# Where own-key units lie, and when their high parts are made, around the stage of x

## What was changed

An own-key unit (n = 1) goes from before the stage of x to behind it. The pieces of x are fetched one unit earlier, and pieces 3 and 4 both wait for X3. Two new places, MO0 and MO1, lie in the region of the squares (`mov_at`) and hold own-key units 3 and 4 once the sum of squares has been read; X0 joins the ring at query unit 9 in place of own-key unit 5. ScalarE and VectorE make no high or low part of an own-key unit between k = 0 and k = 13; the third and fourth squares are added at k = 8 and 9 instead of 9 and 10, the sum of squares and its root go to TensorE and ScalarE one k-tile later.

```diff
--- before.py
+++ after.py
@@ -55,7 +55,7 @@
 
 
 X_PIECES = ((0, 2), (2, 4), (4, 8), (8, 12), (12, 16))
-X_BEFORE = (9, 11, 12, 13, 14)
+X_BEFORE = (8, 10, 11, 12, 13)
 XN_BEFORE = (None, 3, 12, 22)
 N_Q, N_GATE, N_SV, N_RV, N_WSB, N_WRET, N_WOUT = 16, 56, 8, 16, 8, 16, 16
 N_OWN, N_KT = 8, 8
@@ -63,8 +63,8 @@
 
 
 
-FRONT = [("q", n) for n in range(8)] + [("o", 0), ("o", 1)] + [("s", n) for n in range(N_KT)]
-FRONT += [("o", n) for n in range(2, N_OWN)] + [("k", 0)] + [("q", n) for n in range(8, 12)]
+FRONT = [("q", n) for n in range(8)] + [("o", 0)] + [("s", n) for n in range(N_KT)]
+FRONT += [("o", n) for n in range(1, N_OWN)] + [("k", 0)] + [("q", n) for n in range(8, 12)]
 FRONT += [("k", 1)] + [("q", n) for n in range(12, N_Q)] + [("k", j) for j in range(2, H + 1)]
 assert len(FRONT) == N_Q + N_OWN + N_KT + H + 1 and X_BEFORE[0] < FRONT.index(("s", 0))
 U_K = [FRONT.index(("k", j)) for j in range(H + 1)]
@@ -106,8 +106,8 @@
 
 
 
-(X0, X1, X2, X3, XG0, XG1, XG2, XG3, ZE0, ZZ0, VC0, VC1, OUT0, OUT1, OUT2, QT0, GT0, GT1, HO0, HO1, HO2) = range(RING, RING + 21)
-FIRST_RAW = (1, 2, 3, ZZ0, XG2, XG3, X3, 0, 1, 2, 3, ZZ0, 1, 2, 3, ZZ0, 1, 2)
+(X0, X1, X2, X3, XG0, XG1, XG2, XG3, ZE0, ZZ0, VC0, VC1, OUT0, OUT1, OUT2, QT0, GT0, GT1, HO0, HO1, HO2, MO0, MO1) = range(RING, RING + 23)
+FIRST_RAW = (1, 2, 3, ZZ0, XG2, XG3, X3, 0, 1, 2, 3, ZZ0, 1, 2, 3, ZZ0, 1, 2, 3, MO0, MO1)
 FRONT_HIGH = (VC0, VC1, ZE0)
 MID_HIGH = (VC0, VC1, X1)
 BACK_HIGH = (X1, X3, X1, X3, X1)
@@ -148,7 +148,7 @@
     if u < len(FIRST_RAW):
         return [FIRST_RAW[u]]
     if u < U_K[3]:
-        return [1, 2, 3, X3] + [X0] * (u > U_O[4])
+        return [1, 2, 3, X3] + [X0] * (u > U_Q[8])
     if u == U_K[4]:
         return [2]
     if u < U_K[4]:
@@ -311,6 +311,8 @@
         assert G_GS == 10 * GW and all(n < 44 for n in range(N_GATE) if SLOT[U_GATE + n] == GT0)
 
         place_at |= {HO0 + n: ap_at + n * UNIT for n in range(3)}
+
+        place_at |= {MO0: mov_at, MO1: mov_at + UNIT}
         place_at |= {OUT0 + n: ap_at + 11264 + n * UNIT for n in range(PARTS)}
         RAW = {p: sb(f"RAW{p}", [P, UNIT], place_at[p]) for p in sorted(set(SLOT))}
         LOW = {p: sb(f"LOW{p}", [P, UNIT], place_at[p], F32R) for p in sorted(set(SLOT))}
@@ -429,6 +431,8 @@
                     sp.wait_ge(S["xs_made"], 4)
                 if U_S <= u < U_LATE and SLOT[u] == X0:
                     sp.wait_ge(S["zc_mm"], 1)
+                if SLOT[u] in (MO0, MO1):
+                    sp.wait_ge(S["ssq_all"], 1)
                 if SLOT[u] == QT0:
                     sp.wait_ge(S["z_mm"], H)
                     sp.wait_ge(S["a_made"], KEYT)
@@ -472,7 +476,7 @@
             for u in QUEUE:
                 for c in (c for c in range(len(X_PIECES)) if X_BEFORE[c] == u):
                     part = slice(*X_PIECES[c])
-                    if c == len(X_PIECES) - 1:
+                    if c >= 3:
                         sp.wait_ge(S["w_used"], FIRST_RAW.index(X3) + 1)
                     sp.dma_start(XT[:, part, :], xt[:, part, :]).then_inc(S[f"x_in{c}"], 16)
                 if u == 0:
@@ -722,26 +726,25 @@
             queries(2)
             own_keys(1)
             queries_back(1)
-            own_keys(1)
 
             turned(0)
             for k in range(KT):
                 if k + 1 < KT:
                     turned(k + 1)
                 stick_products(k)
-                if k == 10:
+                if k == 11:
                     pe.wait_ge(S["ssq_made"], 1)
                     for half in range(2):
                         mm = pe.matmul(PS[:, 3 + 4 * half, 0:TH], ONES[:, :], SQ[:, 0, 0, half * TH:(half + 1) * TH],
                                        start=True, stop=True)
                     mm.then_inc(S["ssq_all"], 1)
-                if k == 12:
+                if k == 13:
                     pe.wait_ge(S["r_row"], 1)
                     for c in range(KEYT):
                         mm = pe.matmul(PS[:, 3, c:c + 1], RB[:, c * P:(c + 1) * P], IDENT[:, 0:1], start=True, stop=True)
                     mm.then_inc(S["r_cols_mm"], 1)
             cached_scores()
-            own_keys(6)
+            own_keys(7)
             pe.wait_ge(S["z_cached"], 1)
             keys(0)
             new_keys()
@@ -1036,12 +1039,12 @@
             high_unit(4)
             act.wait_ge(S["own_col"], 1)
             query_rows(0)
-            for u in range(5, 9):
+            for u in range(5, 8):
                 high_unit(u)
+            high_x(0)
+            high_unit(8)
             query_rows(1)
-            high_x(0)
             high_x(1)
-            high_unit(9)
             high_x(2)
             for k in range(KT):
                 turned_high(k)
@@ -1051,8 +1054,7 @@
                     square(X_SQUARE[k])
                 if k == 9:
                     act.dma_start(EARLYT[:, :], early_tab).then_inc(S["early_in"], 16)
-                    high_unit(U_O[2])
-                if k == 11:
+                if k == 12:
                     act.wait_ge(S["ssq_all"], 1)
                     for half in range(2):
                         act.activation(RB[:, half * TH:(half + 1) * TH], PS[:, 3 + 4 * half, 0:TH], ACT.Ln, scale=1.0 / DM,
@@ -1063,10 +1065,13 @@
                     act.wait_ge(S["xl_made"], KT)
                     act.wait_ge(S["xs_made"], 4)
                     act.dma_start(DEC[:, :, :], decay_tab).then_inc(S["decay_in"], 16)
-                    high_unit(U_O[3])
-            for n in range(4, 8):
+                if k == 14:
+                    high_unit(U_O[1])
+                if k == 15:
+                    high_unit(U_O[2])
+            for n in range(3, 8):
                 high_unit(U_O[n])
-                if n == 4:
+                if n == 5:
                     own_keys(0)
             high_unit(U_K[0])
             high_unit(U_Q[8])
@@ -1300,7 +1305,7 @@
             def stick_scores():
 
 
-                dve.wait_ge(S["w_used"], U_S + FIRST_RAW[U_S:].index(ZZ0, 2) + 1)
+                dve.wait_ge(S["w_used"], max(u for u in range(U_GATE) if SLOT[u] == ZZ0) + 1)
                 for c in range(1, KEYT):
                     dve.memset(ZZ[:, c, HG * (KEYT - c):HQ], 0.0)
                 dve.wait_ge(S["zs_mm"], KT)
@@ -1467,12 +1472,11 @@
             low_unit(6)
             queries(0)
             low_unit(7)
-            low_unit(8)
             dve.wait_ge(S["own_made"], 4)
             low_x(0)
+            low_unit(8)
+            queries(1)
             low_x(1)
-            queries(1)
-            low_unit(9)
             low_x(2)
             for k in range(KT):
                 turned_low(k)
@@ -1480,23 +1484,23 @@
                     low_x(block)
                 if k == 6:
                     squares(1)
-                if k in (9, 10):
-                    squares(k - 7)
-                if k == 10:
+                if k in (8, 9):
+                    squares(k - 6)
+                if k == 9:
                     square_sum()
                 if k == 12:
                     spread_bias()
-                if k == 11:
-                    low_unit(U_O[2])
                 if k == 14:
                     root_columns()
-                    low_unit(U_O[3])
+                if k == 15:
+                    low_unit(U_O[1])
             stick_scores()
+            low_unit(U_O[2])
             cached_scores()
             dve.wait_ge(S["early_in"], 16)
             dve.tensor_tensor(COSR[:, :], early("cos"), RB[:, :], ALU.mult)
             dve.tensor_tensor(SINR[:, :], early("sin"), RB[:, :], ALU.mult)
-            for u in U_O[4:8] + U_K[:1] + U_Q[8:10]:
+            for u in U_O[3:8] + U_K[:1] + U_Q[8:10]:
                 low_unit(u)
             new_keys()
             key_rows(0)
@@ -1517,8 +1521,8 @@
             retention_weights(0)
             key_rows(2)
             queries(3)
+            low_unit(U_K[3])
             keep_parts()
-            low_unit(U_K[3])
             retention_weights(1)
             key_rows(3)
             low_unit(U_K[4])
```

## The program it belongs to

```python
xn = rmsnorm(x, norm_gain)                       # x: 512 prompt tokens + 8 per sample, 2048 wide
rq, rk, rv, rg, sq, sk, sv, sg, gr, gs = split(xn @ w_in)
z = einsum("bqhd,bkhd->bhqk", sq, keys) * D_SB ** -0.5 + bias       # stick-breaking scores
mask = k_pos < q_pos
log_keep = where(mask, log_sigmoid(-z), 0)
after = cumsum(log_keep, reverse=True) - log_keep
o_sb = where(mask, exp(log_sigmoid(z) + after), 0) @ vals
S_new, o_ret = retention_chunk(S, rope(rq), rope(rk), rv)
merged = sigmoid(gr) * ((GN(o_ret) * silu(rg)) @ w_ret_proj) + sigmoid(gs) * ((o_sb * silu(sg)) @ w_sb_proj)
h = x + merged @ w_out                           # then a final rmsnorm
```

## Baseline

| | |
|---|---|
| time, median of 3 runs | 796.99 us (794.38 to 800.58) |
| the profiled execution's own time | 795.77 us |
| its span on the slowest core (core 6) | 793.9 us |
| spans of the 8 cores | 772.6 to 793.9 us |
| TensorE busy | 763.2 us, 96% |
| VectorE, ScalarE busy | 501.6 us, 389.0 us |
| granted TensorE clock, core 6 / core 1 | 0.915 / 0.944 |
| DMA | 192.01 MB, mean 242 GB/s |
| chain that ended last | TensorE 85%, DMA 9% |

### Profiler output for the unedited kernel

The page is one execution under the profiler, slowest core; times in us unless marked ns, Lnnn a source line. Parts: engine busy times, 40 slices in busy tenths (PEclk is TensorE's granted clock), DMA queues, the critical chain, the costliest instruction groups (busy, mean ns, idle before and its releaser), DMA issues.

```text
span 793.9 us, 10287 instructions; the slowest of 8 cores (772.6 to 793.9 us)
## 1 busy us (share of the span) xinstructions
PE 763.2 (96%) x4296; PEld 584.5 (74%) x4296; DVE 501.6 (63%) x507; ACT 389.0 (49%) x361; POOL 27.2 (3%) x48
## 2 busy tenths in 40 slices
PE   7989599999999999999999999999999999999996
PEld 5579589588789998656767676778999873466663
DVE  2765243655956458785867675754259964579985
ACT  2645321537300224677477776766236520466664
POOL 1000100000001100000000000110000000000000
PEclk9999868989999999888998899999899999888988
DMA  8997531945513434998758674557786889899991
GB/s 257 330 339 255 179 141 64 317 178 208 212 54 113 154 147 154 316 349 320 261 201 332 242 279 169 211 215 265 272 286 235 303 282 331 279 335 347 344 356 42
DMA packets 28643, 192.01 MB, mean 242 GB/s; under 512 B 3492, under 2 KB 4260, under 8 KB 6236
## 3 DMA queue, kind: packets, MB, share of 16 engines
q1 hardware_dynamic: 26524, 184.86, 66.8%
q0 software_dynamic: 1184, 4.20, 1.6%
q10 hardware_dynamic: 888, 2.29, 0.9%
HBM read 188.97 MB, written 2.36 MB: 241 GB/s over the span
## 4 chain that ended last, share of the span: by engine, by line
PE 85%; DMA 9%; DVE 2%; ACT 2%; issue 1%; SPq 0%; DVEq 0%; ACTq 0%
PE PS L550 12%; PE PS L546 12%; PE PS L547 12%; PE PS L842 9%; DMA RAW<-w_all 9%; PE PS L569 8%; PE PS L573 5%; PE PS L533 4%; PE PS L856 4%; PE PS L616 3%; PE PS L603 3%; PE PS L914 2%; PE PS L918 2%; PE PS L915 2%; PE PS L629 1%; PE PS L803 1%
## 5 line engine op out<-in xcount | busy, mean ns | idle before, releaser
L1246 DVE TENSOR_TENSOR LOW<-RAW,HIGH 128x2048 fp32r<-128x2048 f32 x135 | 307.0, 2289 | 82.9 <-ACT HIGH L991 80.5
L991 ACT ACTIVATE HIGH<-RAW 128x2048 fp32r<-128x2048 f32 x135 | 257.7, 1915 | 189.3 <-DMA RAW<-w_all 78.4
L546 PE MATMUL PS<-HIGH,OWNH 128*72 128x512 f32 x312 | 129.0, 414 | 5.8 <-ACT HIGH L991 5.8
L547 PE MATMUL PS<-HIGH,OWNL 128*72 128x512 f32 x312 | 128.7, 412 | 0.0
L550 PE MATMUL PS<-LOW,OWNH 128*72 128x512 f32 x312 | 90.7, 415 | 1.0 <-DVE LOW L1246 0.9
L546 PEld LDWEIGHTS PS<-HIGH,OWNH 128*72 128x72 f32 x312 | 46.7, 150 | 35.2 <-issue 4.5
L550 PEld LDWEIGHTS PS<-LOW,OWNH 128*72 128x72 f32 x312 | 46.3, 151 | 33.9 <-DVE LOW L1246 6.3
L547 PEld LDWEIGHTS PS<-HIGH,OWNL 128*72 128x72 f32 x312 | 46.9, 150 | 27.6 <-issue 0.8
L569 PE MATMUL PS<-XGH,HIGH 128*128 128x260 f32 x288 | 59.5, 288 | 0.0
L569 PE MATMUL PS<-XGL,HIGH 128*128 128x260 f32 x288 | 58.7, 286 | 0.0
L569 PEld LDWEIGHTS PS<-XGH,HIGH 128*128 128x128 f32 x288 | 45.3, 193 | 0.4
(11 more groups left out here) (236 smaller groups left out, 1079.6 us busy)
## 6 DMA issues: line engine op xcount, KB each, us to landing
RAW<-w_all SPq DMA_DIRECT2D x160, 1024.0 KB, 9.1
XN<-xn SPq DMA_DIRECT2D x4, 1024.0 KB, 8.7
XT<-xt SPq DMA_DIRECT2D x3, 1040.0 KB, 17.3
RAW<-w_own SPq DMA_DIRECT2D x3, 1024.0 KB, 6.6
XT<-xt SPq DMA_DIRECT2D x2, 520.0 KB, 24.1
DEC<-decay_tab ACTq DMA_DIRECT2D x1, 1024.0 KB, 6.0
ST<-state SPq DMA_DIRECT2D x1, 1024.0 KB, 9.2
state_new<-ST SPq DMA_DIRECT2D x1, 1024.0 KB, 8.8
```

Source lines behind the costliest of these rows:

```text
L546: pe.matmul(bank[0:OWN, :], high[:, k0 + j, :], wh[:, cols], start=first and j == 0, stop=False)
L547: pe.matmul(bank[0:OWN, :], low[:, k0 + j, :], wh[:, cols], start=False, stop=False)
L991: act.activation(high_part(n)[:, :], RAW[SLOT[u]][:, :], ACT.Copy).then_inc(S["hi_made"], 1)
L1246: dve.tensor_tensor(LOW[slot][:, :], RAW[slot][:, :], high_part(n)[:, :].bitcast(F32), ALU.subtract)\
```

## Measured

Run time went down by 2.1%.

| | before | with the change |
|---|---|---|
| median of 10 runs each | 797.51 us | 784.65 us |
| range of the runs | 794.02 to 801.18 us | 778.11 to 786.34 us |
| ratio, undisturbed runs alone | | 0.9786, 95% interval 0.9705 to 0.9867 |
| span of the profiled slowest core | 793.9 us (core 6) | 779.6 us (core 4) |

What follows compares the result with a forecast made beforehand. TensorE in x's stage was taken as held by a place in memory, what follows as TensorE-bound. 8.8 us wait plus 7.2 us slow clock, less 1 to 2 us for squares, plus 1 us from places: net 15 us, 782 us, range 774 to 790.

Steps and rivals of the forecast that it cites:

- TensorE's wait of 8.8 us for a query part: In x's stage: TensorE waits 8.8 us because the next query high part comes late; the change removes this.
- ScalarE sits in the unit's high part while its load is on the way: In x's stage: in-order ScalarE waits for a 7.04 us load, held 12.5 us until the last square has read.
- The slow clock goes with the wait: Behind the wait in x's stage: clock 0.50, then 0.78, for 10 us each; 5.0 + 2.2 = 7.2 us goes.
- The crowded squares: VectorE in x's stage: squares and sum in two k-tiles delay a query low part, costing about 1 to 2 us.
- The clock of the cached scores stays low: At the cached scores: the granted clock of 0.58 was expected to stay.
- The two new places: Six own units load before the cached scores on an idle queue, saving 1 us of small waits at most.
- The unit moved from the front to behind the stage: Stage begins about 3 us earlier; TensorE pays about as much behind the stage: nothing net.
- It carries to the end: After x's stage: what follows is bound by TensorE, so the net 15 us should reach the end.
- what could take the gain back: Rival: busier TensorE granted less clock later, with crowded squares holding query parts, ends at 798 us; no separate chance given.
- The 15 us that I gave: Whole kernel: the forecast net gain on the slowest core, 15 us.

Runs made afterwards that it cites:

- the other order alone: Kernel before, with both own-key units' high and low parts made at the end of x's stage, nothing else changed: 768.87 us, ratio 0.9889.

## Afterwards

### Why the prediction was right, and where its sum was not

The main cause of the gain, worth about half of it, is one load in one place. In the kernel before, ScalarE stood in the middle of x's stage waiting for an own-key unit that could be fetched only when the last square had read the quarter of x it overlays, and behind it stood the query part that TensorE needed. Exchanging that unit's place with its neighbour's, and nothing else, made the kernel before 0.9% faster (775.0 us, ratio 0.9911, interval 0.9880 to 0.9943). Moving the high and low parts of the two own-key units to the end of the stage, and nothing else, made it 1.1% faster (768.87 us beside 777.99). With the whole change it was 2.1% faster (ratio 0.9786), and 1.6% faster without the two new places, on another chip (764.83 us beside 777.99).

The other half does not hang on that load. With the whole change but the first own-key unit behind the front put into the last quarter of x, and its parts made at k = 9 and 11, the kernel took 781.03 us against 766.89 with the same order and a ring place; 7.7 us of this was a second wait that the edit had brought among the key units, and some 6.5 us the wait in question and what follows it. With the later units held to their places that second wait was gone and the wait in question was not (6.4 us on a core whose clock was as in the other runs). Yet this kernel was still faster than the kernel before (ratio 0.9875, interval 0.9806 to 0.9944), so the rest of the change is worth something of the order of 1% too.

- **TensorE's wait of 8.8 us for a query part goes: right.** It is 1.4 us with the change, and the 1.0 us that the sum of squares had cost is gone too: 9.8 us of waits on the profiled core became 1.4.
- **ScalarE sits in the unit's high part while its load is on the way, and the next query part comes late: right.** ScalarE on core 6 in the kernel before (in brackets the idle time before, and what ended it):

```profile
95.98 1.91 ACT L991 ACTIVATE HIGH<-RAW 128x2048 fp32r<-128x2048 f32 x1 [7.21 <-DMA RAW<-w_all]
97.79 1.07 ACT L1022 ACTIVATE QPH<-PS 128x512 fp32r<-128x512 f32 x2
```

  It was idle for 7.21 us and then made two query parts one right behind the other. The Trainium skill, "PSUM — Partial Sum Buffer", section "Engine vs sequencer instructions", calls the queues of ScalarE and VectorE strictly first in, first out. By that rule the query parts had to stay behind the high part, and the trace agrees: they start at 97.79 us, it at 95.98 us. The work itself was not the trouble: with 1.9 us of ScalarE and 2.3 us of VectorE put back amid the squares, but on a unit that had landed, the kernel took 766.89 us, 2 us from the 764.83 us of the whole change without the new places on the same chip.
- **The slow clock goes with the wait: right for the profiled core, too much for a typical one.** I put 7.2 us on it, 5.0 of them for a window of 10 us at half the clock in which TensorE was busy for 9.01 us only, so 4.5 would have been the sum. On core 6 the stage became 15.2 us shorter (77.7 to 62.5), 8.4 us of it waits, so 6.8 us is left for the clock, by difference. On the median core the stage became 10.65 us shorter, while the two waits there went from 10.0 us to 1.4, so only about 2 us is left for it. A sum worked out on the slowest core holds for that core; since the slowest core sets the time, it served here.
- **The crowded squares delay a query part by 1 to 2 us: right**, TensorE waits 1.4 us for it.
- **The clock of the cached scores stays low: right.** It was 0.58 in one window of core 6 before. With the change it is 0.67 from 110 to 120 us of core 4, where they run from 110.5 to 121.5 us, and 0.78 in the same window of core 6.
- **The two new places save at most 1 us: borne out as far as it goes.** Without them the kernel took 764.83 us (ratio 0.9844, interval 0.9813 to 0.9876) and had no wait at the own-key units behind the stage. The whole change's ratio comes from another chip, and the two intervals overlap, so a small effect isn't excluded.
- **The unit moved from the front to behind the stage costs nothing net: right; but the sum had no term for what else the change does, and that was a miss.** On the median core the stage begins 2.25 us earlier, and from its end to key unit 0 it takes 2.0 us longer (32.25 us, before 30.25). But keeping the new order and adding the rest of the change, bar the places, gave another 4.0 us (768.87 to 764.83). I had overlooked that the diff also sets the low part of key unit 3 ahead of `keep_parts()`: VectorE had made TensorE wait 1.9 us there, and that wait is absent with the change. I had also counted only the harm of crowding the squares. With the old timing of the squares and the new order TensorE waits 2.6 us for their sum at k = 10; with the new timing it waits 1.4 us for a query part and nothing for the sum. How the 4.0 us divide, and what x's pieces fetched one unit earlier add, isn't shown: none of these was run by itself.
- **It carries to the end: on core 6, not on all.** Core 6 was 19.3 us ahead when the key units ended and 20.4 us ahead at the end of its span; the median core was 14.15 ahead and then 10.15. On core 4, 15.0 us became 5.7, and its mean granted clock in the 100 us from 300 us on was lower with the change. The windows of core 4 with the change, and then in the kernel before (PEclk is the third value from the right):

```profile
300.00:400.00 100.00, 97.46 (x450) 65.27 (x449) 70.49 (x55) 65.75 (x59) 2.73 (x3) 0.88 0.84 289
```

```profile
300.00:400.00 100.00, 98.01 (x476) 66.07 (x475) 73.12 (x57) 64.28 (x52) 1.96 (x2) 0.93 0.83 289
```

  I had named the clock as what could take the gain back, and here 0.05 of 100 us is 5 us, an estimate. On core 5 it is the same, 0.94 and then 0.89. But in the kernel before, cores 6 and 7 already stood at 0.89 in the same stretch, and with the change at 0.89 and 0.88, so this may be the luck of a core in one execution and no effect of the change. That stays open.

The errors lie on opposite sides: a clock term too large for most cores and a gain not carried to the end on every core, against terms of 4 us or more left out. The 15 us that I gave is between the 12.9 us of the medians and the 17 us of the ratio, but that it came so near is in part luck: the load's place, on which the whole sum rested, gave some 7 us when it alone was changed, on another chip.

### What to carry to other kernels

When an in-order engine both prepares data for the stage that is running and for the one that comes, look at each "prepare ahead" instruction and ask when its input can exist at the earliest: a buffer place that is released late stops the engine long before the data is wanted. Give the late place to the unit that is wanted last, or put the instruction behind the stage; either gave 0.9 to 1.1% here, half of the gain or more. And when an experiment changes one place in a ring that is assigned by last use, print the whole assignment, since every later unit may move with it.

### What the runs showed of the hardware

- **The same short wait costs one core more than another.** With the other order alone every core waited 2.5 to 2.6 us for the sum of squares at about 91 us. On cores 1, 4 and 6 the stage took 63.7 us, on the other five 66.8 to 68.6 us. The windows of core 1 and then of core 2 (PEclk is the third value from the right):

```profile
90.00:100.00 10.00, 7.44 (x56) 6.99 (x55) 4.22 (x7) 1.95 (x5) 3.98 (x3) 1.00 0.96 322
100.00:110.00 10.00, 10.00 (x76) 9.60 (x75) 2.89 (x8) 4.64 (x5) 0.00 (x0) 1.00 0.85 297
```

```profile
90.00:100.00 10.00, 7.43 (x33) 6.71 (x32) 3.98 (x4) 1.98 (x5) 4.58 (x3) 0.67 0.94 269
100.00:110.00 10.00, 10.00 (x65) 9.63 (x65) 1.62 (x4) 0.89 (x3) 0.00 (x0) 0.82 0.65 233
```

  TensorE had been busy before the wait on both. On core 1 the granted clock was 1.00, so it stayed at the upper level, 2.4 GHz; on core 2 the mean of 0.67 and 0.82 means that part of each window went at the lower one, 1.2 GHz. The Trainium skill, "TensorE: Matmul & The Clock Gate", section "What's actually happening", says that the gate passes half or all of the pulses by how busy the engine has been of late. By that rule, the trace agrees with the two levels: a k-tile's products took 3.63 us behind the long wait in the kernel before and 1.99 us ahead of it.
- **A busy TensorE can be granted little.** The cached scores, 64 matmuls of 8 columns each, filled 127.6 to 137.8 us of core 6 in the kernel before. TensorE is shown busy (its matmuls' ends are modelled) for the whole window from 130 to 140 us, and its granted clock there was 0.58, after a window at 1.00 and with no wait between.
- **Chips, or the same chip at other times, differ by more than the change is worth.** The kernel before took 797.51 us where the result was measured and 777.99 us where the first experiments ran; which of the two it is isn't shown. The mean clocks of the cores in the profiled executions were 0.915 to 0.944 at the first, in both kernels, and 0.970 to 0.988 at the second, in four kernels. So each kernel is set beside the kernel before on its own chip, and a ratio from one chip beside that from another is the weaker comparison.
